# Token rows for the experts: an indirect transfer and transposes in place of one-hot products

## The chip, the cores and the metric

The kernel runs on one core of a Trainium2 chip. The metric is the device time of one execution in microseconds, as the median of several runs. Before the change it is 1413.23 us (three runs, 1409.88 to 1414.62).

## The reference, cut to what matters

The program is a trunk of two layers on 256 tokens of 1024 float32 features. Each layer has a mixer, followed by a channel mixer: a dense SwiGLU in the first layer, eight experts in the second. The change touches the experts only.

```python
def moe_ffn(h, w_router, w1, w3, w2):          # h: (1, 256, 1024), normalised
    t = h.reshape(-1, D)
    logits = (t @ w_router).astype(float32)     # 8 experts
    top_v, top_i = lax.top_k(logits, 2)
    gate = softmax(top_v)
    combine = sum(one_hot(top_i, 8) * gate[..., None], axis=1)
    out = zeros_like(t)
    for e in range(8):                          # w1, w3: 1024 x 3584, w2: 3584 x 1024
        out += combine[:, e:e+1] * ((silu(t @ w1[e]) * (t @ w3[e])) @ w2[e])
    return out
```

Only the tokens that chose an expert have a weight other than zero, so the kernel computes each expert on its own tokens alone.

## The kernel before, in words

**Steps.** After the router, the kernel runs one step per expert, j = 0 to 7. A step has room for 128 tokens; with the inputs at hand no expert has more, so there are eight steps (seven in a hardware loop, the last one written out). Each token that chose expert j has a slot number from 0 to 127.

**Precision.** Large products are made from fp32r halves. A weight tile is split into a high part (ScalarE copies it, `high13` and `high2`) and a low part (VectorE subtracts, `low13` and `low2`); the same is done with activations. Each product is then three fp32r products. The weights of the up projections (`moe_w1`, `moe_w3`) come in 28 chunks of 1 MB per expert through SyncE's queue into a ring of four tiles, those of the down projection (`moe_w2`) in 28 chunks of 512 KB through GpSimd's queue (`load_w2`, L546) into another ring of four. GpSimd issues down load i of a step when VectorE has made the low part of chunk i - 4.

**Gathering.** The rows of an expert's tokens must stand in `xsel_h` and `xsel_l` as 8 blocks, features on the partitions and slots in the columns. In `gather` (L1677) TensorE makes them: for each of 8 blocks of 128 features it multiplies the normalised tokens `xs` (two tiles of 128 tokens) by a matrix `onehot` (tokens by slots), in full fp32, which makes 16 products. They go to PSUM banks 2 and 3. ScalarE then copies each bank to `xsel_h` (`gathered_high`), and VectorE subtracts to make `xsel_l` (`gathered`, L1252). VectorE makes `onehot` from the slot numbers (`make_onehot`, L1216), for the next expert behind chunk 20. It is also transposed to `onehotT`, which `scatter` uses to bring an expert's output back to the tokens.

**Order of the work.** It is written out by hand for each engine, as a function `step` for TensorE (L1751), VectorE (L1298) and ScalarE (L850). On TensorE a step runs over the chunks c = 5 to 27: `up(j, c)` (12 products of 512 columns), then `down(j, c - 5)` (6 such products). Behind every fourth chunk, `turn` transposes a block of the expert's SwiGLU product (four transposes), which `turned_high` and `turned_low` copy and split. Then TensorE gathers for expert j + 1. The last five down blocks of expert j alternate with the first five up blocks of expert j + 1: up(j + 1, 0), down(j, 23), turn(j, 6), up(j + 1, 1), down(j, 24), and so on. VectorE at this place subtracts the gathered rows first, and then makes `product(j, 6)`, the last SwiGLU product of expert j. `up` waits for the low part of its weights, and for its first two chunks for the gathered rows. I call the place between chunk 27 and the next up block a boundary. There are seven.

GpSimd has hardly any arithmetic in this stage. Its program is the down loads, in order, 28 for each expert. The space `xT` (L187) holds the transposed x for the router, and is free after it.

Of the kernel before, what the change touches and what calls it, by code (L numbers as in the profile page):

```python
# [20 lines left out]
fp32 = mybir.dt.float32  # L21
fp32r = mybir.dt.float32r
i32 = mybir.dt.int32
# [5 lines left out]
P = 128  # L29
SEQ, D, L = 256, 1024, 2  # L30
NT = SEQ // P
# [5 lines left out]
DFF, DFE, E = 2752, 3584, 8  # L37
# [5 lines left out]
PASS = 128  # L43
NJ = E * (SEQ // PASS)
KH = KD // 2
R13, R2 = 4, 4
# [28 lines left out]
def trunk(nc, x, mix_norm_g, w_in, conv_w, conv_b, w_q, w_k, w_v, w_if, b_if, skip_m,  # L75
# [4 lines left out]
    with ctx:  # L80
        def sb(name, shape, dt=fp32):
            return ctx.enter_context(nc.sbuf_tensor(name, shape, dt))

        def sem(name):
            return ctx.enter_context(nc.semaphore(name))
# [109 lines left out]
        slot_of = carve(NJ * NT).rearrange("p (j t) -> p j t", t=NT)  # L195
        comb = carve((NJ + 1) * NT).rearrange("p (j t) -> p j t", t=NT)
        assert at[0] <= XT_AT
        top_i = sb("top_i", [P, NT, 8], u32)
        last_f = sb("last_f", [1, 2])
        last_ij = sb("last_ij", [1, 1], i32)  # L200
# [107 lines left out]
        tot_ps = sem("totals_in_psum")  # L308
        route_r = sem("routing_ready")
        oh_r = sem("onehot_ready")  # L310
        gx_ps = sem("gathered_in_psum")
        ohT_ps = sem("onehot_transposed")
        ohT_r = sem("onehotT_ready")
# [145 lines left out]
        def _(pool):  # L459
            links = [0]  # L460

            def link(ins):
# [15 lines left out]
                                    base=0, pattern=[[-1, H], [0, P]], channel_multiplier=1)  # L478
            nc.gpsimd.iota(slot_no[:], pattern=[[1, PASS]], base=0,
                           channel_multiplier=0, allow_small_or_imprecise_dtypes=True)  # L480
            nc.gpsimd.iota(expert_no[:], pattern=[[0, NT], [1, E]], base=0,
                           channel_multiplier=0, allow_small_or_imprecise_dtypes=True
                           ).then_inc(s_const, 1)
# [62 lines left out]
            def load_w2(j, e, i):  # L546

                n = w2_slot(W2_MOE + i, j)
                pool.dma_start(w2[n][:], moe_w2[0, bass.ds(e, 1), i * P:(i + 1) * P, :]  # L549
                               .rearrange("a p d -> p (a d)")).then_inc(w2_rdy[n], 16)  # L550
# [5 lines left out]
            pool.wait_ge(num_ps, L * H)  # L556
            pool.dma_start(gainb, ffn_norm_g[1:2, :].to_broadcast((P, D))).then_inc(s_gain, 16)
            rsqrt(3)
            for i in range(R2, N2):
                load_w2(0, 0, i)  # L560
            with pool.Fori(1, E) as e:
                for i in range(N2):
                    load_w2(e, e, i)
            pool.wait_ge(route_r, 1)
            last_step = pool.value_load(last_ij[0:1, 0:1], min_val=E - 1, max_val=NJ - 1)
            with pool.If(last_step >= E):
                with pool.Fori(0, E) as e:
                    for i in range(N2):
                        load_w2(e + E, e, i)
            with pool.Else():  # L570
                pool.nop()
            pool.wait_ge(var_r, 5)
# [4 lines left out]
        def _(act):  # L577
# [244 lines left out]
            for half in range(2):  # L822
                nc.scalar.activation(y_h[:, 4 * half:4 * half + 4], ones_pp[:].unsqueeze(1).to_broadcast((P, 4, P)),
                                     ACT.Copy, scale=0.0).then_inc(yh_r, 1)
            act.wait_ge(route_r, 1)
            last_step = act.value_load(last_ij[0:1, 0:1], min_val=E - 1, max_val=NJ - 1)

# [63 lines left out]
        def _(dve):  # L891
# [324 lines left out]
            def make_onehot(j):  # L1216

                for t in range(NT):
                    slots = slot_of[:, j, t:t + 1] if isinstance(j, int) else slot_of[:, bass.ds(j, 1), t]
                    ins = V.tensor_scalar(onehot[:, t], slot_no[:], slots, None, ALU.is_equal)  # L1220
                ins.then_inc(oh_r, 1)
# [76 lines left out]
            def step(j, last):  # L1298

                for c in range(LAG, N13):  # L1300
                    if c % 4 == 0:
                        product(j, c // 4 - 1)
                    if c % 4 == 1:
                        turned_low(j, c // 4 - 1)
                    if c == 8:
                        add_scattered(j, 0)
                    if c == 10:
                        add_scattered(j, 1)
                    if c + 1 < N13 or not last:
                        low13(j, W13_MOE + c + 1)  # L1310
                    low2(j, W2_MOE + c - LAG + 1)
                    if c == 20 and not last:
                        dve.wait_ge(ohT_ps, j + 1)
                        make_onehot(j + 1)
                if not last:
                    gathered(j + 1)
                for c in range(LAG):
                    if c == 0:
                        product(j, NB - 1)
                    if c == 1:  # L1320
                        turned_low(j, NB - 1)
                    if not last:
                        if c == 4:
                            product(j + 1, 0)
                        low13(j, W13_MOE + N13 + c + 1)
                    if c < 4 or not last:
                        low2(j, W2_MOE + N2 - LAG + c + 1)
                for half in range(2):
                    dve.wait_ge(yh_r, j * 2 + (half + 3))
                    ks = slice(4 * half, 4 * half + 4)  # L1330
                    ins = V.tensor_tensor(y_l[:, ks], pb[:, 4 + half, :].rearrange("p (k c) -> p k c", k=4),
                                          y_h[:, ks].bitcast(fp32), ALU.subtract)
                ins.then_inc(yl_r, 1)
# [18 lines left out]
        def _(pe):  # L1352
# [324 lines left out]
            def gather(j):  # L1677

                pe.wait_ge(oh_r, j + 1)
                for i in range(2):  # L1680
# [4 lines left out]
                                     start=t == 0, stop=t == NT - 1)  # L1685
                    ins.then_inc(gx_ps, 1)

            def scatter(j, t, bank=2):

                if t == 0:  # L1690
                    pe.wait_ge(yl_r, j + 1)
                    pe.wait_ge(ohT_r, j + 1)
                elif bank == 2:
                    pe.wait_ge(x_moe, j * NT + t)
                for half in range(2):
                    for i, y in enumerate((y_h, y_l)):
                        ins = mm(pb[:, bank + half, :], onehotT[:, t, :], y[:, 4 * half:4 * half + 4],  # L1697
                                 start=i == 0, stop=i == 1)
                ins.then_inc(sct_ps, 1)
# [51 lines left out]
            def step(j, last):  # L1751

                for c in range(LAG, N13):
                    if c == 6:
                        scatter(j, 0)
                    if c == 9:
                        scatter(j, 1)
                    up(j, c)
                    down(j, c - LAG)
                    if c == 17:  # L1760
                        for t in range(NT):
                            ins = nc.tensor.transpose(pb[:, 7, t * P:(t + 1) * P], onehot[:, t, :], ident[:])
                        ins.then_inc(ohT_ps, 1)
                    if c % 4 == 0:
                        turn(j, c // 4 - 1)
                if not last:
                    pe.wait_ge(x_moe, j * NT + NT)
                    gather(j + 1)
                for c in range(LAG):
                    if not last:  # L1770
                        up(j + 1, c)
                    down(j, N2 - LAG + c)
                    if c == 0:
                        turn(j, NB - 1)
                if not last:
                    turn(j + 1, 0)

# [27 lines left out]
```

## Time and profile before

| | |
|---|---|
| median of the runs | 1413.23 us |
| profiled execution, its own time | 1417.29 us |
| span of the profile | 1415.3 us |
| TensorE busy | 1387.9 us (98%) |
| VectorE busy | 1122.4 us (79%) |
| ScalarE busy | 909.3 us (64%) |
| GpSimd busy | 177.1 us (13%) |
| mean granted clock of TensorE | 0.986 |
| transfers over the span | 417.83 MB, 295 GB/s |
| up loads / down loads of the experts | 224 of 1024 KB / 224 of 512 KB |

The span is the time from the first to the last instruction of one profiled execution; its own time contains a little more around it. Busy times are shares of the span. Matmuls are pipelined, so a busy TensorE is not one at its peak. Idle time of an engine costs nothing while another one sets the pace. The granted clock is given as a fraction of 2.4 GHz, and has two levels, 1.00 and 0.50. In the rows PE is TensorE, DVE VectorE, ACT ScalarE and POOL GpSimd; L12 is line 12 of the kernel. An fp32 product leaves two records, an fp32 transpose one.

### The profile page before, as it was taken

The numbers are of one execution on the slowest core, as the hardware profiler recorded it, in microseconds if no ns is written. First come the engines' busy times: TensorE is split into PE (matmuls) and PEld (weight loads), VectorE is DVE, ScalarE is ACT, GpSimd is POOL, SyncE is SP. The second block draws the span as 40 slices with busy tenths as digits, with TensorE's granted clock in tenths as the row PEclk, the third lists the DMA queues.
The fourth block names the chain that finished last, engine by engine and source line by source line (L and its number), as shares of the span: only waits on it lengthen the run. The fifth ranks groups of instructions, "written<-read, shape, count | busy, mean of one in ns | idle before, by whom it ended". The sixth has DMA issues, their size and how long they took to land.

```text
span 1415.3 us, 19089 instructions
## 1 busy us (share of the span) xinstructions
PE 1387.9 (98%) x6460; PEld 1151.7 (81%) x6460; DVE 1122.4 (79%) x1063; ACT 909.3 (64%) x865; POOL 177.1 (13%) x301
## 2 busy tenths in 40 slices
PE   8999999999999999999999999999999999999995
PEld 6888888878888888888888888888888888888883
DVE  5676444557769879888988988898898889889885
ACT  5645344436466767677777777677677767767772
POOL 2311000002101111111111111111111111111110
PEclk9999999999989999999999999999999999999997
DMA  9248656542449999998999999899999989989992
GB/s 303 96 148 280 195 180 194 180 143 96 141 142 343 387 368 329 365 373 329 356 383 356 346 360 374 328 350 390 341 356 363 373 324 361 384 329 370 361 337 74
DMA packets 199582, 417.83 MB, mean 295 GB/s; under 512 B 13132, under 2 KB 39860, under 8 KB 199540
## 3 DMA queue, kind: packets, MB, share of 16 engines
q1 hardware_dynamic: 163844, 287.99, 57.8%
q0 software_dynamic: 35504, 129.25, 23.9%
q8 instruction: 24, 0.39, 0.1%
q14 instruction: 18, 0.15, 0.0%
q10 hardware_dynamic: 192, 0.05, 0.0%
HBM read 416.21 MB, written 1.05 MB: 295 GB/s over the span
## 4 chain that ended last, share of the span: by engine, by line
PE 95%; DVE 2%; issue 2%; POOL 1%; ACT 0%; DMA 0%; POOLq 0%; DVEq 0%; ACTq 0%
PE pb L1722 43%; PE pb L1743 21%; PE pb L1368 21%; PE pb L1683 2%; PE pb L1730 2%; PE pb L1697 1%; PE pb L1460 1%; PE pb L1472 1%; PE pb L1384 1%; POOL arena L529 1%; PE pb L1374 1%; DVE s13l L917 0%; PE pb L1590 0%; DMA prm<-in_ffn_norm_g 0%; PE pb L1662 0%
## 5 line engine op out<-in xcount | busy, mean ns | idle before, releaser
L917 DVE TENSOR_TENSOR s13l<-w,s13h 128x2048 fp32r<-128x2048 f32 x269 | 614.6, 2285 | 21.6 <-ACT s13h L591 15.6
L591 ACT ACTIVATE s13h<-w 128x2048 fp32r<-128x2048 f32 x269 | 513.4, 1915 | 35.1 <-DMA w<-in_moe_w 34.3
L1722 PE MATMUL pb<-s13h,hT_h 128*128 128x512 f32 x896 | 354.9, 396 | 0.0
L1722 PE MATMUL pb<-s13h,hT_l 128*128 128x512 f32 x896 | 349.3, 390 | 0.0
L1722 PE MATMUL pb<-s13l,hT_h 128*128 128x512 f32 x896 | 348.8, 389 | 0.0
L923 DVE TENSOR_TENSOR s2l<-w,s2h 128x1024 fp32r<-128x1024 f32 x246 | 299.9, 1219 | 13.6 <-PE pb L1368 12.1
L598 ACT ACTIVATE s2h<-w 128x1024 fp32r<-128x1024 f32 x246 | 257.5, 1053 | 7.7 <-DMA w<-in_moe_w 7.6
L549 POOL DMA_DIRECT2D w<-in_moe_w x224 | 118.9, 531 | 899.3 <-DVE s2l L923 886.5
L1722 PEld LDWEIGHTS pb<-s13h,hT_l 128*128 128x128 f32 x896 | 168.1, 188 | 35.8
L1722 PEld LDWEIGHTS pb<-s13h,hT_h 128*128 128x128 f32 x896 | 168.3, 188 | 33.5 <-DVE s13l L917 0.5
L1722 PEld LDWEIGHTS pb<-s13l,hT_h 128*128 128x128 f32 x896 | 168.4, 188 | 33.2
L1368 PE MATMUL pb<-s13h,hT_h 128*128 128x512 f32 (+1 forms) x368 | 148.7, 404 | 4.2 <-DVE s13l L951 1.7
L840 ACT ACTIVATE gT_h<-pb 128x512 fp32r<-128x512 f32 x56 | 33.6, 601 | 177.2 <-PE pb L1730 177.2
L1368 PE MATMUL pb<-s13h,hT_l 128*128 128x512 f32 (+1 forms) x368 | 144.7, 393 | 0.0
L1368 PE MATMUL pb<-s13l,hT_h 128*128 128x512 f32 (+1 forms) x368 | 144.4, 392 | 0.0
L1743 PE MATMUL pb<-s2h,gT_h 128*128 128x512 f32 x448 | 138.1, 390 | 1.5 <-DVE gT_l L1289 1.5
L1743 PE MATMUL pb<-s2h,gT_l 128*128 128x512 f32 x448 | 138.2, 390 | 0.0
L1743 PE MATMUL pb<-s2l,gT_h 128*128 128x512 f32 x448 | 137.9, 389 | 0.0
L1743 PEld LDWEIGHTS pb<-s2h,gT_h 128*128 128x128 f32 x448 | 83.9, 188 | 19.5 <-issue 1.7
L1743 PEld LDWEIGHTS pb<-s2l,gT_h 128*128 128x128 f32 x448 | 84.1, 188 | 17.5
L1743 PEld LDWEIGHTS pb<-s2h,gT_l 128*128 128x128 f32 x448 | 84.1, 188 | 17.5
L1289 DVE TENSOR_TENSOR gT_l<-pb,gT_h 128x512 fp32r<-128x512 f32 x56 | 38.7, 690 | 73.6 <-ACT gT_h L840 73.6
(234 smaller groups left out, 1148.9 us busy)
## 6 DMA issues: line engine op xcount, KB each, us to landing
w<-in_moe_w SPq DMA_DIRECT2D x224, 1024.0 KB
w<-in_moe_w POOLq DMA_DIRECT2D x224, 512.0 KB, 6.6
w<-in_dense_w SPq DMA_DIRECT2D x40, 512.0 KB
w<-in_w_in SPq DMA_DIRECT2D x15, 1024.0 KB
w<-in_dense_w POOLq DMA_DIRECT2D x21, 512.0 KB, 5.3
w<-in_w_out SPq DMA_DIRECT2D x8, 1024.0 KB
w<-in_dense_w SPq DMA_DIRECT2D x4, 384.0 KB
x_sb<-in_x SPq DMA_DIRECT2D x2, 512.0 KB, 4.9
```

The lines of the kernel that those rows point to most:

```text
L549: pool.dma_start(w2[n][:], moe_w2[0, bass.ds(e, 1), i * P:(i + 1) * P, :] .rearrange("a p d -> p (a d)")).then_inc(w2_rdy[n], 16)
L591: nc.scalar.activation(s13h[:, n % HI], w13_wide[n % R13], ACT.Copy).then_inc(w13_hi, 1)
L598: nc.scalar.activation(s2h[:, m % HI], w2[m % R2][:], ACT.Copy).then_inc(w2_hi, 1)
L840: nc.scalar.activation(eT_h, pb[:, 6, :].rearrange("p (b s) -> p b s", b=4), ACT.Copy).then_inc(gTh_r, 1)
L917: V.tensor_tensor(s13l[:, n % LO], w13_wide[n % R13], s13h[:, n % HI].bitcast(fp32), ALU.subtract).then_inc(w13_lo, 1)
L923: V.tensor_tensor(s2l[:, m % LO], w2[m % R2][:], s2h[:, m % HI].bitcast(fp32), ALU.subtract).then_inc(w2_lo, 1)
L1289: V.tensor_tensor(eT_l, pb[:, 6, :].rearrange("p (b s) -> p b s", b=4), eT_h.bitcast(fp32), ALU.subtract).then_inc(egT_r, 1)
L1368: ins = mm(out, x[a], w[b], start=start and i == 0, stop=stop and i == 2)
L1683: ins = mm(pb[:, 2 + i, (k % 4) * PASS:(k % 4 + 1) * PASS], xs[:, t, k * P:(k + 1) * P], onehot[:, t, :], start=t == 0, stop=t == NT - 1)
L1722: ins = mm(pb[:, q // 2, :], y[:, x, :], v[:, k, :], start=x == 0 and i == 0, stop=x == KD - 1 and i == 2)
L1730: ins = nc.tensor.transpose(pb[:, 6, i * P:(i + 1) * P], m_g[:, i * P:(i + 1) * P], ident[:])
L1743: ins = mm(pb[:, 4 + half, :], g[:, m % 4, :], w[:, half * 512:(half + 1) * 512], start=m == 0 and i == 0, stop=m == N2 - 1 and i == 2)
```

## The change

Once the tokens are normalised, ScalarE's queue stores them as a table `x_rows` in device memory (two transfers of 512 KB). For each of the experts 1 to 7, TensorE multiplies the one-hot columns by a column of token numbers (two fp32 products with one column, behind chunk 22). This gives for each of the 128 slots the number of its token, or zero for an empty slot. VectorE copies the numbers to `token_at` as integers. GpSimd issues, behind down load 25, an indirect transfer of 128 rows of 4 KB from the table into `xg`, a part of the space of `xT`. TensorE transposes the eight blocks of `xg` into PSUM banks 2 and 3, where the products stood. Expert 0 is still gathered by products. At the boundary TensorE runs down(j, 23) ahead of up(j + 1, 0), and VectorE makes the last product ahead of the gathered rows' low parts. GpSimd waits for the stored table before its fifth down load of expert 0. The last expert's loads are taken out of GpSimd's loop.

```diff
--- before.py
+++ after.py
@@ -195,6 +195,10 @@
         slot_of = carve(NJ * NT).rearrange("p (j t) -> p j t", t=NT)
         comb = carve((NJ + 1) * NT).rearrange("p (j t) -> p j t", t=NT)
         assert at[0] <= XT_AT
+        x_rows = nc.dram_tensor("x_rows", (SEQ, D), fp32, kind="Internal").ap()
+        xg = xT.rearrange("p k s -> p (k s)")[:, 0:D]
+        token_no = sb("token_no", [P, NT])
+        token_at = sb("token_at", [P, 1], i32)
         top_i = sb("top_i", [P, NT, 8], u32)
         last_f = sb("last_f", [1, 2])
         last_ij = sb("last_ij", [1, 1], i32)
@@ -308,6 +312,10 @@
         tot_ps = sem("totals_in_psum")
         route_r = sem("routing_ready")
         oh_r = sem("onehot_ready")
+        s_rows = sem("normalised_rows_stored")
+        ix_ps = sem("token_numbers_in_psum")
+        ix_r = sem("token_numbers_ready")
+        s_xg = sem("rows_gathered")
         gx_ps = sem("gathered_in_psum")
         ohT_ps = sem("onehot_transposed")
         ohT_r = sem("onehotT_ready")
@@ -478,6 +486,8 @@
                                     base=0, pattern=[[-1, H], [0, P]], channel_multiplier=1)
             nc.gpsimd.iota(slot_no[:], pattern=[[1, PASS]], base=0,
                            channel_multiplier=0, allow_small_or_imprecise_dtypes=True)
+            nc.gpsimd.iota(token_no[:], pattern=[[P, NT]], base=0,
+                           channel_multiplier=1, allow_small_or_imprecise_dtypes=True)
             nc.gpsimd.iota(expert_no[:], pattern=[[0, NT], [1, E]], base=0,
                            channel_multiplier=0, allow_small_or_imprecise_dtypes=True
                            ).then_inc(s_const, 1)
@@ -556,17 +566,34 @@
             pool.wait_ge(num_ps, L * H)
             pool.dma_start(gainb, ffn_norm_g[1:2, :].to_broadcast((P, D))).then_inc(s_gain, 16)
             rsqrt(3)
-            for i in range(R2, N2):
-                load_w2(0, 0, i)
-            with pool.Fori(1, E) as e:
-                for i in range(N2):
-                    load_w2(e, e, i)
+            def gather_rows():
+
+                pool.indirect_dma_start(out=xg, out_offset=None, in_=x_rows,
+                                        in_offset=bass.IndirectOffsetOnAxis(ap=token_at[:, 0:1], axis=0)
+                                        ).then_inc(s_xg, 16)
+
+            def load_down(j, e, first=0, gather=True):
+
+                for i in range(first, N2):
+                    if gather and i == 25:
+                        pool.wait_ge(ix_r, j + 1)
+                    load_w2(j, e, i)
+                    if gather and i == 25:
+                        gather_rows()
+
+            pool.wait_ge(s_rows, 16 * NT)
+            load_down(0, 0, first=R2)
+            with pool.Fori(1, E - 1) as e:
+                load_down(e, e)
+            load_down(E - 1, E - 1, gather=False)
             pool.wait_ge(route_r, 1)
             last_step = pool.value_load(last_ij[0:1, 0:1], min_val=E - 1, max_val=NJ - 1)
             with pool.If(last_step >= E):
-                with pool.Fori(0, E) as e:
-                    for i in range(N2):
-                        load_w2(e + E, e, i)
+                pool.wait_ge(ix_r, E)
+                gather_rows()
+                with pool.Fori(0, E - 1) as e:
+                    load_down(e + E, e)
+                load_down(2 * E - 1, E - 1, gather=False)
             with pool.Else():
                 pool.nop()
             pool.wait_ge(var_r, 5)
@@ -822,6 +849,10 @@
             for half in range(2):
                 nc.scalar.activation(y_h[:, 4 * half:4 * half + 4], ones_pp[:].unsqueeze(1).to_broadcast((P, 4, P)),
                                      ACT.Copy, scale=0.0).then_inc(yh_r, 1)
+            act.wait_ge(xs_a, 1)
+            act.wait_ge(xs_d, 1)
+            for t in range(NT):
+                act.dma_start(x_rows[t * P:(t + 1) * P, :], xs[:, t, :]).then_inc(s_rows, 16)
             act.wait_ge(route_r, 1)
             last_step = act.value_load(last_ij[0:1, 0:1], min_val=E - 1, max_val=NJ - 1)
 
@@ -1312,11 +1343,13 @@
                     if c == 20 and not last:
                         dve.wait_ge(ohT_ps, j + 1)
                         make_onehot(j + 1)
+                    if c == 23 and not last:
+                        dve.wait_ge(ix_ps, j + 1)
+                        V.tensor_copy(token_at[:], pb[:, 7, 2 * P:2 * P + 1]).then_inc(ix_r, 1)
+                product(j, NB - 1)
                 if not last:
                     gathered(j + 1)
                 for c in range(LAG):
-                    if c == 0:
-                        product(j, NB - 1)
                     if c == 1:
                         turned_low(j, NB - 1)
                     if not last:
@@ -1685,6 +1718,15 @@
                                      start=t == 0, stop=t == NT - 1)
                     ins.then_inc(gx_ps, 1)
 
+            def turn_rows(j):
+
+                pe.wait_ge(s_xg, 16 * j)
+                for i in range(2):
+                    for k in range(4 * i, 4 * i + 4):
+                        ins = nc.tensor.transpose(pb[:, 2 + i, (k % 4) * PASS:(k % 4 + 1) * PASS],
+                                                  xg[:, k * P:(k + 1) * P], ident[:])
+                    ins.then_inc(gx_ps, 1)
+
             def scatter(j, t, bank=2):
 
                 if t == 0:
@@ -1763,15 +1805,24 @@
                         ins.then_inc(ohT_ps, 1)
                     if c % 4 == 0:
                         turn(j, c // 4 - 1)
+                    if c == 22 and not last:
+                        pe.wait_ge(oh_r, j + 2)
+                        for t in range(NT):
+                            ins = mm(pb[:, 7, 2 * P:2 * P + 1], onehot[:, t, :], token_no[:, t:t + 1],
+                                     start=t == 0, stop=t == NT - 1)
+                        ins.then_inc(ix_ps, 1)
                 if not last:
                     pe.wait_ge(x_moe, j * NT + NT)
-                    gather(j + 1)
+                    turn_rows(j + 1)
                 for c in range(LAG):
+                    if c == 0:
+                        down(j, N2 - LAG)
                     if not last:
                         up(j + 1, c)
-                    down(j, N2 - LAG + c)
                     if c == 0:
                         turn(j, NB - 1)
+                    else:
+                        down(j, N2 - LAG + c)
                 if not last:
                     turn(j + 1, 0)
```

## Rows read from the trace of the kernel before

**Rows 1.** The page, shares of the chain that ended last, by engine.

```profile
PE 95%; DVE 2%; issue 2%; POOL 1%; ACT 0%; DMA 0%; POOLq 0%; DVEq 0%; ACTq 0%
```

**Rows 2.** Busy time by stretch: length, engines, PE clock, DMA share, GB/s.

```profile
771.57:894.82 123.25, 123.25 (x576) 102.59 (x576) 108.07 (x80) 87.68 (x75) 14.85 (x29) 1.00 0.97 357
400.00:410.00 10.00, 10.00 (x51) 9.93 (x51) 6.74 (x33) 7.93 (x7) 0.00 (x0) 0.50 0.01 2
490.00:500.00 10.00, 10.00 (x48) 8.28 (x47) 8.03 (x9) 5.42 (x6) 1.06 (x2) 1.00 1.04 399
777.00:779.00 2.00, 2.00 (x10) 1.64 (x9) 2.00 (x2) 1.53 (x2) 0.00 (x0) 1.00 0.07 27
```

**Rows 3.** The chain in order of time: start us, us, what.

```profile
758.86 0.44 PE pb L1730 x4
...
770.21 1.36 PE pb L1743 x6
771.57 3.57 PE pb L1683 x32
775.14 2.74 PE pb L1722 x12
```

**Rows 4.** The chain, around the routing of the tokens.

```profile
404.54 0.43 PE pb L1669 x2
```

**Rows 5.** Timeline around one boundary: start, us, what [idle before, releaser].

```profile
759.96 0.69 DVE L1289 TENSOR_TENSOR gT_l<-pb,gT_h 128x512 fp32r<-128x512 f32 x1 [2.15 <-ACT gT_h L840]
...
762.77 1.22 DVE L923 TENSOR_TENSOR s2l<-w,s2h 128x1024 fp32r<-128x1024 f32 x1
...
764.63 0.53 POOL L549 DMA_DIRECT2D w<-in_moe_w  x1 [5.65 <-DVE s2l L923]
...
767.97 0.53 POOL L549 DMA_DIRECT2D w<-in_moe_w  x1 [2.81 <-DVE s2l L923]
...
773.39 0.60 ACT L813 ACTIVATE hT_h<-pb 128x512 fp32r<-128x512 f32 x1 [3.74 <-PE pb L1683]
774.02 0.69 DVE L1257 TENSOR_TENSOR hT_l<-pb,hT_h 128x512 fp32r<-128x512 f32 x1 [3.36 <-ACT hT_h L813]
...
777.01 2.29 DVE L917 TENSOR_TENSOR s13l<-w,s13h 128x2048 fp32r<-128x2048 f32 x1
```

**Rows 6.** Issues at 764, 887, 286, 288 us: KB each, us to landing.

```profile
w<-in_moe_w POOLq DMA_DIRECT2D x1, 512.0 KB, 6.1
...
w<-in_moe_w POOLq DMA_DIRECT2D x1, 512.0 KB, 5.4
...
w<-in_moe_w POOLq DMA_DIRECT2D x1, 512.0 KB, 5.2
...
w<-in_moe_w POOLq DMA_DIRECT2D x1, 512.0 KB, 4.8
```

**Rows 7.** Timeline of GpSimd, two loads issued close together.

```profile
286.27 0.54 POOL L549 DMA_DIRECT2D w<-in_moe_w  x1 [11.56 <-DVE s2l L923]
288.96 0.54 POOL L549 DMA_DIRECT2D w<-in_moe_w  x1 [2.14 <-DVE s2l L923]
```

**Rows 8.** The page, DMA issues: the stores of the output.

```profile
out<-x_sb SPq DMA_DIRECT2D x2, 512.0 KB, 2.7
```

**Rows 9.** Timeline of TensorE, behind two idle times.

```profile
289.14 0.47 PE L1368 MATMUL pb<-s2h,gT_h 128*128 128x512 f32 x1 [1.81 <-DVE gT_l L1171]
...
1391.04 0.72 PE L1743 MATMUL pb<-s2h,gT_h 128*128 128x512 f32 x2 [1.49 <-DVE gT_l L1289]
```

**Rows 10.** Busy time by stretch, behind the same two idle times.

```profile
292.00:294.00 2.00, 2.00 (x6) 1.16 (x5) 0.90 (x2) 0.00 (x0) 0.00 (x0) 0.50 0.47 186
1391.00:1394.00 3.00, 2.96 (x12) 2.17 (x12) 2.27 (x2) 1.08 (x2) 0.00 (x0) 1.00 0.00 0
```

**Rows 11.** The chain, two stretches in which the clock fell.

```profile
289.14 7.46 PE pb L1368 x18
...
350.66 6.39 PE pb L1368 x20
```

## The prediction

> **What bounds the kernel now.** I read the shares of the chain first, then busy time by stretch, then the chain and the timeline around one expert boundary, since that is where the change works. In the chain's shares TensorE holds 95% of the span [rows 1]. In the expert stage the step from 771.57 to 894.82 us lasts 123.25 us, TensorE is busy for all of it at full clock, and VectorE is busy for 108.07 and ScalarE for 87.68 [rows 2]. So inside a step no other engine and no transfer is late by the time TensorE wants it, and a step is as long as TensorE's own list of instructions. That gives two questions. How many microseconds leave that list, and does the new transfer arrive before TensorE comes to it?
>
> **The products that go.** The gather for the next expert is one piece of the chain, 3.57 us for 32 records (16 full fp32 products, two records each), between the six down products that end at 771.57 and the next up products at 775.14 [rows 3]. There are seven such boundaries. The eighth gather, for expert 0, stays.
>
> **The transposes that come.** Eight 128 x 128 transposes take their place. The four transposes of the expert product are the same operation on the same shape and take 0.44 us of the chain [rows 3], so eight take 0.88 us. The boundary is shorter by 3.57 - 0.88 = 2.69 us.
>
> **The token numbers.** Two fp32 products per step, one-hot columns by a single column of token numbers, are four records. The nearest row is a product of the same stationary size with 8 columns: 0.43 us for two records [rows 4], at the clock of 0.50 of that stretch [rows 2]. At full clock this is 0.108 us a record, 0.43 us for the four. The lower end is nothing, the upper end 0.86, the price at half clock. They stand behind the 23rd chunk of the up projection, and their one-hot columns are made two chunks before, so I give them no wait. What is left to gain is 2.69 - 0.43 = 2.26 us a boundary, 15.8 us in all.
>
> **The copy of the numbers, and VectorE.** One copy of a single column from PSUM on VectorE has no row; it lies between 0 and the 0.69 us of a subtraction of 512 columns [rows 5], and I take 0.2, as it is one column. It stands ahead of the product and the low parts of chunk 25 onward, but at 759.96 VectorE had idled 2.15 us for ScalarE [rows 5], and that swallows it. Without that idle time it would cost its 0.2 us, 1.4 us over seven boundaries.
>
> **The new order at the boundary.** The last SiLU product of an expert goes ahead of the low parts of the gathered rows on VectorE, and one block of down products goes ahead of the first up block on TensorE. Before, VectorE sat idle 3.36 us until 774.02 [rows 5], so the product fits there. After the transposes the chain is ScalarE copy 0.60, VectorE subtraction 0.69 for the first half [rows 5]. The down block that now lies over it takes 1.36 us [rows 3], and the first half of the transposes is done 0.44 us before the second, so 1.80 us of TensorE work cover 1.29 us plus handover. The new order is worth nothing by itself; without it about 0.9 us a boundary would be bare. VectorE's next low part started at 777.01 [rows 5]. Its predecessors now end earlier, so this one is not later. I put the reordering at 0, with ends of -0.3 and +0.5 a boundary.
>
> **The transfer: is it late?** This decides the case. GpSimd issues the gather right behind down-weight load 25 of the step. That load was issued at 764.63, held until then by the low part that VectorE made from 762.77, and takes 0.53 us to issue [rows 5]. So the gather can be issued at 765.16 at the earliest, and TensorE comes to it at 771.57, 6.94 us after load 25 was issued. Both points hang on TensorE's own pace (VectorE's low part follows TensorE's transposes at 758.86 through ScalarE), so shortening the boundary doesn't change their distance. No row shows an indirect transfer. The bounds are these. A load at this very place lands 5.4 to 6.1 us after its issue [rows 6]. If the gather, of the same 512 KB, did the same from 765.16, it would land at 770.6 to 771.3, in time. But it stands in the same queue behind load 25. The pair of loads issued at 286.27 and 288.96 [rows 7] landed 5.2 and 4.8 us after issue [rows 6], at 291.47 and 293.76, so the second came 2.29 us behind the first. With this distance the gather lands 7.7 to 8.4 us after load 25's issue, against the 6.94 that it has, and TensorE waits 0.8 to 1.5 us. The upper end of the unknown is an indirect issue that takes 2 us more than a plain one on GpSimd (about the 2.81 us that GpSimd idles before the next load [rows 5], beyond which that load is late as well), which makes the wait 3.5 us. I take the queued pair, the nearest row, and 1.1 us of wait. What waits behind it on TensorE is everything. The others get the time as slack.
>
> The Trainium skill (DMA: Bandwidth & Descriptors, Anatomy of one DMA) prices a transfer issued from GpSimd at about 2.0 us plus its bytes over 436 GB/s, 3.2 us here as an estimate. By that the gather would be down long before TensorE and the sum would be 15.8 us. The trace disagrees for this stage (5.4 to 6.1 us for the same bytes [rows 6]), since the engines are shared with the other weights, and the measurement decides.
>
> **The rest.** GpSimd's room before the next load is 2.81 us [rows 5], so later down-weight loads don't slip unless the indirect issue is longer. The table in memory costs two 512 KB stores from ScalarE's queue, issued once the first gathered rows are through. A store of that size landed in 2.7 us [rows 8], transfers were nearly absent from 400 to 410 (share 0.01 [rows 2]), and GpSimd's first load that waits for the table isn't due before the first low part of the down weights, some microseconds later. I put it at 0, with an upper end of 2 us, once. The 512 KB more per step come in a stage whose transfer engines still idle behind the boundary (share 0.07 at 777 to 779 [rows 2]). Cost 0.
>
> **Sum.** A boundary changes by -3.57 + 0.88 + 0.43 + 1.1 = -1.16 us, seven of them by -8.1 us. The profiled execution took 1417.3 us (span 1415.3), so its like would take 1409.2. It lies 4.1 us over the median of the runs, 1413.2, so the forecast is **1405.1 us**.
>
> **Rivals.** *A, the gather is in time.* If plain and queued transfers overlap fully, the wait is 0 and the whole 15.8 us are gained, 1397.4 us. For it: load 25 and the gather together are 1 MB, and landings at this place are the short ones. Against: the pair of rows 6.
>
> *B, late, and the clock falls.* If the wait passes about 2 us, the time lost is more than the wait. TensorE idled 1.81 us before 289.14 and 1.49 us before 1391.04 [rows 9]; the granted clock was 0.50 at 292 to 294 after the first and 1.00 at 1391 to 1394 after the second [rows 10]. Twelve products take 2.74 us at full clock [rows 3]. In a stretch with a fall 20 took 6.39 us, 1.8 us lost, and from 289.14 on 18 took 7.46 us, 3.4 us lost [rows 11]. With a wait of 2.3 us and the cheaper fall, a boundary changes by -2.26 + 2.3 + 1.8 = +1.84 us, seven by +12.9 us, 1426.1 us. It decides from a wait of about 1.8 us, that is, if the indirect issue on GpSimd takes 0.7 us more than I allow. For it: all seven boundaries run the same code in the same order, so what happens at one can happen at all. Against: it takes a landing 1.2 us later than the pair suggests.
>
> *C, late, without a fall.* A wait of 2.3 us alone eats the gain: -2.26 + 2.3, 1413.5 us, no change.
>
> *D, the transfers become the bound.* A step moves 28 x (1024 + 512) KB = 44.04 MB, at 357 GB/s and a share of 0.97 [rows 2]. If this rate is all that there is, 512 KB (0.52 MB) more make a step 123.25 x 44.56 / 44.04 = 124.7 us, +1.45 us, seven +10.2 us, 1423.4 us. Against it stands the stretch 490 to 500 at 399 GB/s and the idle engines at 777 [rows 2]. The Trainium skill (DMA: Bandwidth & Descriptors, Bandwidth) puts a core's share of its memory at about 358 GB/s, which speaks for D; the 399 GB/s of the trace speak against it as a ceiling here.
>
> **How the numbers follow.** My forecast (wait of 0.4 to 1.7 us) 0.42, A 0.24, B 0.14, C 0.12, D 0.08. The likeliest's own range is 1400 to 1410. About 0.3% (4.2 us) is what can be told from no change here: faster is under 1409.0, which takes a wait under 1.7 us, slower over 1417.5. Faster 0.62 (nearly all of the forecast and A, less the part where the terms at 0 aren't), slower 0.21 (B, D's bulk, a little of C), same 0.17. The range takes in A and C and reaches into D: 1396 to 1421.
>
> **What would show it.** Right: in the chain each boundary has about 0.9 us of transposes and a wait of TensorE for the gather near 1 us, seven times; the four token records lie at 0.43; steps last 122.1 us; the indirect issue on GpSimd takes under 1.5 us. A: no wait of TensorE at the transposes, steps of 121.0 us. B: a granted clock under 1.00 in the expert stage and products at nearly twice their time behind the boundary. C: waits of over 2 us with the clock at 1.00. D: ScalarE's waits for weights grow and TensorE waits for low parts in the middle of steps. The forecast is wrong if the steps are not equally shortened, if TensorE waits for VectorE at the first up block, or if time goes at 410 to 450 us.

## The result

The changed kernel takes 1417.54 us (median of 20 runs, 1413.74 to 1421.46), the kernel before in the same session 1411.37 us (20 runs, 1409.55 to 1414.62). The ratio is 1.0039, with a 95% interval of 1.0030 to 1.0048: slower by some 6 us, where I had forecast faster by 8.

What TensorE waited for in the changed kernel, longest first (engine, line, who ended the wait: us in total, times, longest):

```profile
PE pb L1726 <- DMA arena<-x_rows,token_at: 18.1, 7, 3.6
PE pb L1407 <- POOL expert_no L491: 4.0, 1, 4.0
```

Before, no such wait stood in an expert step, since TensorE was busy for all of its 123.25 us [rows 2]. Now it waits at each of the seven boundaries for the gathered rows, 2.6 us on average. The shares of the chain say the same, and answer to [rows 1]:

```profile
PE 87%; DMA 4%; issue 3%; DVE 2%; ACT 2%; POOL 1%; POOLq 0%; DVEq 0%; ACTq 0%
```

GpSimd and the boundary in the timeline of the changed kernel, the place of [rows 5]:

```profile
761.93 0.53 POOL L559 DMA_DIRECT2D w<-in_moe_w  x1 [5.83 <-DVE s2l L954]
...
762.76 1.59 POOL L571 DMA_INDIRECT arena<-x_rows,token_at  x1 [0.31 <-issue]
...
765.28 0.54 POOL L559 DMA_DIRECT2D w<-in_moe_w  x1 [0.92 <-DVE s2l L954]
...
771.61 1.09 PE L1726 MATMUL pb<-ident,arena 128*128 128x128 f32 x8 [2.73 <-DMA arena<-x_rows,token_at]
```

Load 25 is issued at 761.93 and TensorE wants the rows at 771.61 - 2.73 = 768.88, 6.95 us later. I had 6.94. But the indirect issue starts 0.31 us after the plain one has ended and takes 1.59 us, and the rows land late. The seven gathers of the changed kernel (median us from the start of the issue to landing):

```profile
arena<-x_rows,token_at POOLq DMA_INDIRECT x7, 8.6
```

The chain at two boundaries, the first with the clock at full speed, the second with a fall. Both answer to [rows 3]:

```profile
762.76 8.80 DMA arena<-x_rows,token_at
...
771.61 1.09 PE pb L1726 x8
772.70 1.39 PE pb L1785 x6
774.09 2.73 PE pb L1764 x12
```

```profile
637.90 8.00 DMA arena<-x_rows,token_at
...
645.95 1.09 PE pb L1726 x8
647.04 2.51 PE pb L1785 x6
649.55 3.22 PE pb L1764 x12
```

The same eight transposes, six and twelve products take 1.09 + 1.39 + 2.73 = 5.21 us at the first and 6.82 us at the second. The busy time by stretch shows why (length, engines, granted clock, DMA share, GB/s):

```profile
646.00:650.00 4.00, 4.00 (x16) 3.35 (x17) 2.73 (x3) 3.36 (x4) 0.00 (x0) 0.62 1.03 410
772.00:776.00 4.00, 4.00 (x23) 3.38 (x22) 3.07 (x3) 3.70 (x4) 0.00 (x0) 1.00 0.94 371
```

Behind four of the seven waits (at 646, 895, 1022 and 1148 us) the clock falls to half, and each fall costs 1.6 us. The length of the wait alone doesn't tell which: the four were 1.92, 2.48, 3.60 and 2.74 us long, the three without a fall (at 523, 772 and 1273 us) 2.45, 2.73 and 2.16 us.

The spans of the two profiled executions, 1415.3 and 1417.9 us, differ by only 2.6 us, partly because the clock also falls at places ahead of the experts that the change doesn't touch. From 250 to 300 us, for example, the granted clock was 0.93 before and 1.00 after. The expert products begin at 412.13 before, and at 406.72 after (first line: before):

```profile
412.13 14.07 PE pb L1722 x60
...
406.72 5.55 PE pb L1764 x24
```

So the changed kernel's profiled execution has a lead of 5.4 us ahead of the stage, and that is luck: two runs below with the same code there fell to 0.93 as well (`e6_kept_busy`, `e12_pause_behind_load_25`). From the first expert product to its end it is 8.0 us longer than the one before. I therefore compare steps with steps, and medians with medians.

### The profile page after: what moved, and what is told of

It reads as the page before. It is cut to its first block, busy times and chain, and to the rows that moved or that the text cites. A ratio compares the mean times of both kernels' runs of the same rounds, so it can differ in the third digit from the quotient of the medians.

```text
span 1417.9 us, 18756 instructions
## 1 busy us (share of the span) xinstructions
PE 1375.0 (97%) x6320; PEld 1136.7 (80%) x6320; DVE 1123.5 (79%) x1070; ACT 906.4 (64%) x865; POOL 188.0 (13%) x309
## 4 chain that ended last, share of the span: by engine, by line
PE 87%; DMA 4%; issue 3%; DVE 2%; ACT 2%; POOL 1%; POOLq 0%; DVEq 0%; ACTq 0%
PE pb L1764 39%; PE pb L1401 20%; PE pb L1785 19%; DMA arena<-x_rows,token_at 4%; PE pb L1772 2%; PE pb L1739 1%; DVE s2l L954 1%; ACT s13h L618 1%; PE pb L1493 1%; PE pb L1505 1%; PE pb L1407 1%; ACT s2h L625 1%; PE pb L1726 1%; POOL arena L539 1%; PE pb L1417 1%
```

## The experiments

All ratios are to the kernel before, run beside it. The edits are shortened, and are made to the changed kernel where nothing else is said.

**The gather one load earlier.**

```diff
-                    if gather and i == 25:          (both places)
+                    if gather and i == 24:
```

> The changed kernel with one edit: GpSimd issues the gather behind down load 24 of the step, not behind load 25, about 6.4 us earlier. Theory L (the change is slower only because the gathered rows land 2.6 us after TensorE wants them, 18.1 us over seven boundaries, and the clock falls behind four of these waits): the rows now land about 3.5 us ahead of TensorE, no wait at the transposes, granted clock 1.00 in the expert stage, steps of about 121.0 us, ratio to the kernel before 0.989 (about -15.8 us). Rival O (the additions or the new order have a cost of their own, such as the 512 KB more per step or the stores of the table): the wait is gone, but steps stay over 122.5 us and ScalarE waits longer for weights; ratio 0.995 or more.

Ratio 0.9883 (0.9864 to 0.9901), 1394.46 us against 1411.46. No wait for the rows is left in the stage. The chain at a boundary, the timeline of GpSimd, and two whole steps:

```profile
640.04 1.36 PE pb L1785 x6
641.40 0.87 PE pb L1726 x8
642.27 1.40 PE pb L1785 x6
643.67 2.75 PE pb L1764 x12
```

```profile
628.10 0.53 POOL L559 DMA_DIRECT2D w<-in_moe_w  x1 [3.74 <-DVE s2l L954]
628.93 0.99 POOL L571 DMA_INDIRECT arena<-x_rows,token_at  x1 [0.30 <-issue]
```

```profile
519.94:641.01 121.07, 121.07 (x556) 100.28 (x554) 108.20 (x82) 87.73 (x75) 15.55 (x29) 1.00 1.00 368
641.01:762.12 121.11, 121.11 (x555) 100.31 (x554) 108.22 (x82) 87.37 (x75) 15.78 (x29) 1.00 1.00 368
```

The gather lands 7.0 us (median) after an issue at 628.93, at about 636, and TensorE wants it at 641.40. Steps are 121.1 us long with TensorE busy throughout. Everything that the change removes and adds but the wait is in this number, and it is what rival A was priced at. Rival O falls: the stores and the 512 KB more have no cost of their own. ScalarE does wait longer for the up weights here (29.1 us against 23.7 from 520 to 1270 us), but TensorE waits for nothing in these steps. This kernel beats both.

**Load 25 cut to 16 rows.**

```diff
-                pool.dma_start(w2[n][:], moe_w2[..., i * P:(i + 1) * P, :] ...)
+                r = 16 if i == 25 else P
+                pool.dma_start(w2[n][0:r], moe_w2[..., i * P:i * P + r, :] ...)
```

> The changed kernel, but down load 25 of each step brings 16 of its 128 rows, so that the gather has nearly nothing ahead of it in GpSimd's queue (part of the weights is left out). Theory Q (the gather is late since it queues behind load 25): it lands in 6.0 to 6.5 us after its issue instead of 8.6, the wait of TensorE falls from 2.6 to about 0.3 us, ratio about 0.991. Theory I (the indirect issue itself and the making of its descriptors are the cost): it still takes 8 us or more, wait of 2 us or more, ratio 1.000 or more.

Ratio 0.9968 (0.9956 to 0.9981). Transfer and wait of TensorE:

```profile
arena<-x_rows,token_at POOLq DMA_INDIRECT x7, 7.5
```

```profile
PE pb L1727 <- DMA arena<-x_rows,token_at: 10.5, 7, 2.1
```

It lands 1.1 us sooner after its issue, and the waits shrink by 7.6 us in all, 1.1 us each. Both theories named too extreme a number: the queue is part of the lateness, and 1.5 us a boundary remain without it.

**A plain transfer in its place.**

```diff
-                pool.indirect_dma_start(out=xg, out_offset=None, in_=x_rows, in_offset=...)
+                pool.dma_start(xg, x_rows[0:P, :])
```

> The changed kernel with a plain transfer of the table's first 128 rows at the place of the indirect one (so the rows are not the experts' own), everything else kept, load 25 ahead of it. Theory I (indirect issue is the cost): GpSimd's issue takes 0.53 us instead of 1.62, the rows land 7.2 to 7.8 us after their issue, which is the pair's 2.3 us behind load 25, and TensorE waits 1.0 to 1.5 us; no or few falls of the clock; ratio 0.995 to 0.998. Theory Q (queueing alone): it lands as late as the indirect one, 8.6 us after its issue, wait over 2 us, ratio 1.000 or more.

Ratio 0.9919 (0.9897 to 0.9941), better than either expected.

```profile
arena<-x_rows POOLq DMA_DIRECT2D x7, 512.0 KB, 6.8
```

```profile
PE pb L1724 <- DMA arena<-x_rows: 5.2, 6, 2.0
```

A plain transfer of the same size, in the same queue behind the same load, costs 5.2 us of waits over the stage, and the indirect one 18.1. The indirect form, with the rows that it names, costs 12.9 us, 1.8 us a boundary. This is the largest single piece.

**The new order alone**, with the gather still made of products (on the kernel before):

```diff
+                product(j, NB - 1)
                 if not last:
                     gathered(j + 1)              (VectorE; TensorE: down(j, 23) ahead of up(j + 1, 0))
-                    if c == 0:
-                        product(j, NB - 1)
```

> The kernel before, with the new order at the boundary alone: a down block ahead of the first up block on TensorE, the last product ahead of the gathered rows on VectorE. The gather is still made of products. Theory L says that the order costs and brings nothing: steps of 123.2 us, ratio 1.000 (0.998 to 1.002). Rival: the order has a price, 0.3 us or more a boundary, ratio over 1.002, with TensorE waiting for a low part.

Ratio 0.9999 (0.9988 to 1.0010), and a step of the same length as in [rows 2]:

```profile
525.00:648.25 123.25, 123.25 (x576) 102.64 (x576) 108.14 (x80) 87.85 (x75) 14.66 (x28) 1.00 0.98 358
```

**The old order with the early gather.**

```diff
-                    if gather and i == 25:          (both places)
+                    if gather and i == 24:
                 (and the order of TensorE and VectorE at the boundary as before)
```

> Gather behind load 24 as in the fastest one so far, but the order at the boundary as before: TensorE goes to the first up block straight after the transposes, VectorE makes the last product behind the gathered rows. By the prediction's own step the copies of 0.60 and 0.69 us lie bare: TensorE waits about 0.9 us for the gathered rows' low part at each boundary and perhaps for the next weights' low part, steps of 122.0 us, ratio 0.9925 to 0.994. Rival (the order is worth nothing with transposes either): steps of 121.1 us, ratio 0.988.

Ratio 0.9926 (0.9910 to 0.9942). The chain at a boundary:

```profile
642.88 0.45 PE pb L1727 x4
643.33 0.02 issue
643.36 0.61 ACT hT_h L840
643.96 0.02 issue
643.99 0.70 DVE hT_l L1288
644.69 0.12 issue
644.81 3.01 PE pb L1765 x12
```

After the first four transposes the chain goes through ScalarE's copy and VectorE's subtraction, with TensorE idle for 1.1 us of it. A boundary lasts 122.4 - 121.1 = 1.3 us longer. The order is worth nothing with products and 1.3 us a boundary with transposes.

**All indices different.**

```diff
-                        V.tensor_copy(token_at[:], pb[:, 7, 2 * P:2 * P + 1])
+                        V.tensor_copy(token_at[:], token_no[:, 0:1])
```

> The changed kernel, gather behind load 25, but the indices given to the transfer are 0 to 127, all different, in place of the expert's token numbers, whose empty slots all name row 0 (so the rows are not the experts' own). Rival R (reading one row of the table again and again slows the transfer): it lands in about 8.0 us instead of 8.6, near the plain one's 6.8 plus the 1.1 us longer issue, TensorE waits under 2.1 us a boundary, ratio 0.998 to 1.000. Theory I (the making of the descriptors is the cost, whatever they name): 8.6 us, wait 2.6 us, ratio 1.004 as the changed kernel.

Ratio 1.0018 (0.9999 to 1.0036). The issue keeps its 1.61 us, but

```profile
arena<-x_rows,token_at POOLq DMA_INDIRECT x7, 8.0
```

```profile
PE pb L1726 <- DMA arena<-x_rows,token_at: 13.1, 7, 2.1
```

The rows land 0.6 us sooner and the waits lose 5.0 us, 0.7 us each. The interval of the ratio touches that of the changed kernel, so the verdict rests on the waits. Reading row 0 for every empty slot costs about 0.7 us a boundary, if it is the repeats that do it: the rows 0 to 127 are also read in order here, and no run separates the two. I had not thought of it in the prediction.

**TensorE kept busy ahead of the wait.**

```diff
+                for i in range(8):
+                    mm(pb[:, 7, 3 * P:4 * P], ident[:], ones_pp[:], start=True, stop=True)
                 pe.wait_ge(s_xg, 16 * j)
```

> The changed kernel, gather behind load 25, but TensorE runs eight small fp32 products (16 records of 128 columns, about 1.8 us) ahead of its wait for the rows, into a part of PSUM that nothing reads. Theory C (part of the loss is the clock that falls behind the long waits, four of seven boundaries, about 1.9 us each): the rows land at the same time, the rest of the wait is about 0.8 us, no fall of the clock in the expert stage, about 7 to 8 us faster than the changed kernel: ratio 0.998 to 0.999. Rival (the waits alone are the loss): same time as the changed kernel, 1.004.

Ratio 0.9996 (0.9987 to 1.0005). A stretch of six steps, and what is left of the wait:

```profile
526.00:1268.00 742.00, 738.78 (x3420) 612.90 (x3420) 649.21 (x486) 526.15 (x450) 98.69 (x174) 1.00 0.98 360
```

```profile
PE pb L1728 <- DMA arena<-x_rows,token_at: 4.5, 7, 1.1
```

The rows land 8.4 us after their issue, hardly sooner, but the clock is 1.00 throughout, and the six steps last 123.7 us in the mean where those of the changed kernel lasted 125.0. In the ratios the kernel gains 0.0043, 6 us, from useless work alone. That is the price of the falls, 4 x 1.6 us by the profile.

**The gather one load later.**

```diff
-                    if gather and i == 25:
+                    if gather and i == 26:          (behind load 26; the wait for the numbers stays)
```

> The changed kernel with the gather one load later, behind load 26, 3.3 us later. Theory L (each microsecond of lateness is one of TensorE's wait, plus falls of the clock): the wait grows from 2.6 to about 5.9 us at each boundary, the clock falls at all seven, ratio 1.022 to 1.026. Rival (later in the step the transfer engines are freer, so that the rows land sooner after their issue): wait about 5 us. The issue on GpSimd tells whether the 1.62 us belong to the place behind load 25 alone (then 1.0 us here) or to every place late in the step.

Ratio 1.0278 (1.0261 to 1.0295).

```profile
PE pb L1726 <- DMA arena<-x_rows,token_at: 41.2, 7, 6.5
```

5.9 us a boundary, 3.3 us more than in the changed kernel, for an issue 3.3 us later: nothing behind TensorE's wait takes a part of it back. Steps lasted 128.2 to 129.7 us, 1.2 to 2.7 us more than 121.1 + 5.9; the clock fell at the boundaries. The issue took 1.6 us here too, and 2.0 at the first boundary, so load 25 just ahead of it isn't the cause. The ratio lies a little over the range that I gave.

**Why the indirect issue takes 1.6 us here and 1.0 us one load earlier.** Four runs. The first put 40 empty instructions ahead of it:

```diff
                     if gather and i == 24:
+                        for _ in range(40):
+                            pool.nop()
                         gather_rows()
```

> Gather behind load 24, with 40 empty instructions of GpSimd ahead of its issue, so that it is issued while VectorE works on the weights and not while it idles. Theory V (an indirect issue takes 1.6 us beside a busy VectorE and 1.0 us beside an idle one): the issue takes about 1.6 us here too, against 1.00 us without the delay; the rows still land in time, ratio 0.988. Rival (it is load 25 in the queue, or something else of the later place, that made it 1.6 us): the issue stays at 1.0 us.

Ratio 0.9863 (0.9844 to 0.9883), and the issue came no later than without them, so the run says nothing on its cause. The next used real arithmetic:

```diff
                     if gather and i == 24:
+                        nc.gpsimd.tensor_tensor(pool_fill, ones4, ones4, ALU.mult)
                         gather_rows()
```

> The 40 empty instructions of the last try did not move the issue. Here GpSimd multiplies 128 x 512 numbers that nothing reads (about 1.4 us) between load 24 and the gather, so that the gather is issued beside VectorE's work on the weights. Theory V (an indirect issue is slower beside a busy VectorE): the issue takes about 1.6 us, against 1.00 us straight behind load 24, where VectorE idles. Rival (the place behind load 25, with its transfers in flight, made it 1.6 us): it stays at 1.0 us. The rows still land before TensorE wants them, so the ratio stays at 0.988 in either case.

Ratio 0.9870 (0.9839 to 0.9901). The issue started at 628.97, beside a short subtraction read from PSUM, and took 1.01 us; the long subtraction began at 629.50, so only the last 0.5 us of the issue lay beside it. The same filler behind load 25 of the changed kernel:

> The changed kernel, gather behind load 25, with the multiplication of 128 x 512 numbers on GpSimd (1.05 us, nothing reads them) between the load and the gather. If the 1.62 us of the issue come from following a load too closely at this place, it takes 1.0 us here and the rows land only about 0.4 us later than in the changed kernel. If they belong to the place, it stays at 1.6 us and the wait of TensorE grows by about 0.9 us to 3.5 us.

1432.46 us, a single run. Waits of 25.1 us in all, 3.6 each. Here the filler took 1.92 us in place of 1.05, and the issue 1.81:

```profile
643.51 1.92 POOL L587 TENSOR_TENSOR arena<-ones_pp 128x512 f32<-128x512 f32 x1
645.60 1.81 POOL L573 DMA_INDIRECT arena<-x_rows,token_at  x1 [0.17 <-issue]
```

```profile
642.25 2.29 DVE L954 TENSOR_TENSOR s13l<-w,s13h 128x2048 fp32r<-128x2048 f32 x1
644.45 2.07 DVE L960 TENSOR_TENSOR s2l<-w,s2h 128x1024 fp32r<-128x1024 f32 x1
```

So not the issue alone is slow at this place, but GpSimd's arithmetic too. And VectorE pays as well: its subtraction behind the filler takes 2.07 us where it takes 1.22 elsewhere. That turned the question back to VectorE, and the last run put two fillers behind load 24:

> With one multiplication on GpSimd between load 24 and the gather, the issue began while VectorE worked on a short piece read from PSUM, and only its last 0.5 us lay beside the long subtractions of the weights; it took 1.0 us. Behind load 25 the same multiplication took 1.92 us in place of 1.05, and the issue 1.81. So here two multiplications stand between load 24 and the gather, which puts the whole issue beside VectorE's long subtractions. Theory V (GpSimd is slower beside these subtractions, in its arithmetic and in making the descriptors alike): the second multiplication takes about 1.9 us and the issue 1.6 to 1.8 us. Rival (the place behind load 25 or later is slow for another reason): 1.05 and 1.0 us. The rows still land in time, ratio 0.988.

Ratio 0.9882 (0.9846 to 0.9919). The timeline of GpSimd and VectorE:

```profile
628.69 1.05 POOL L589 TENSOR_TENSOR arena<-ones_pp 128x512 f32<-128x512 f32 x1
628.83 0.69 DVE L1328 TENSOR_TENSOR gT_l<-pb,gT_h 128x512 fp32r<-128x512 f32 x1 [2.33 <-ACT gT_h L879]
629.44 2.45 DVE L956 TENSOR_TENSOR s13l<-w,s13h 128x2048 fp32r<-128x2048 f32 x1
629.90 2.89 POOL L574 DMA_INDIRECT arena<-x_rows,token_at  x1 [0.17 <-issue]
```

With the issue wholly beside the subtraction of the weights it takes 2.89 us in the mean of all seven, against 1.00 beside an idle VectorE. It ends at 632.79, 0.9 us after the subtraction that runs until 631.89. In the changed kernel the subtraction beside it ends at 763.50 and the issue at 764.35, 0.85 us later:

```profile
761.21 2.29 DVE L948 TENSOR_TENSOR s13l<-w,s13h 128x2048 fp32r<-128x2048 f32 x1
```

My expectation for the second filler failed: it began beside the subtraction read from PSUM, ahead of the long one, and stayed at 1.05 us. Of the VectorE work seen here, only the subtractions with both operands in SBUF hold GpSimd up. Plain loads do not feel it. Load 25 was issued at 761.93 in the middle of the same subtraction, in 0.53 us. The Trainium skill (SBUF — State Buffer, SBUF: two separate sides) says that VectorE with two SBUF inputs and a GpSimd operation that reads SBUF take one shared port pair by turns, each for a whole instruction. The trace agrees, with GpSimd's filler at 1.92 us for 1.05 and VectorE's subtraction at 2.07 for 1.22. The indices lie in SBUF, and the indirect issue waits the subtraction out. That reading them is what makes the difference between the two forms is argued here, not shown by a run.

## Why the prediction was wrong, point by point

- **What bounds the kernel** held: with the rows in time, 2.15 us less of TensorE's list is 2.15 us less of a step (123.25 to 121.1).
- **Products, transposes and token numbers** held within 0.1 us. The transposes cost 0.87 and about 0.04 more behind them. The token numbers were 0.43 by my sum and about 0.5 by the chain of the changed kernel: 0.34 for the four records, and 0.17 on the up block behind them (2.89 us where others take 2.72).

```profile
622.63 0.34 PE pb L1811 x4
622.97 2.89 PE pb L1764 x12
```

- **The copy and the new order.** The copy of the numbers took 0.15 us (I had 0.2) and was hidden. The order costs nothing, as forecast, and what it covers was sized at 0.9 us and measured at 1.3. Of this, 1.06 us are TensorE's wait for the low part, where I had left out the handovers; where the rest goes no run shows.
- **The distance** between load 25 and TensorE's wish, 6.94 us, and that it doesn't change, held to 0.01 us at the boundary shown.
- **The transfer is where it failed.** I took the landing of a queued pair of plain loads and 1.1 us of wait. For a plain transfer this was a fair price, 5.2 us measured over the stage where 7.7 had been forecast, but in part by luck. The two loads of my pair were issued 2.69 us apart, so their landings 2.29 us apart don't show what standing right behind another transfer costs. In the run with the plain transfer, load 25 and the rows were issued at 758.20 and 758.72 and landed 5.6 and 6.8 us later, 1.7 us apart. The transfer of the change is indirect, and the term measured 2.6 us a boundary, above what the row used for it could say. The runs take the extra 1.8 us apart. The issue takes 1.1 us longer than a plain one (1.62 against 0.53), of which 0.6 us are VectorE's subtraction beside it; a gap of 0.3 us stands ahead of it; and repeated rows cost 0.7 us. These sum to 2.1, a little over the 1.8. I had the possibility in the bounds, as an issue up to 2 us longer, but set the value at the plain row. "The nearest row" shared size and queue, and differed in kind. What the Trainium skill says of the shared port pair (SBUF — State Buffer, SBUF: two separate sides) bore on this change, and I did not weigh it. In the sum, 7 x 1.1 = 7.7 us of waits became 18.1, and the falls of the clock, which it had at nothing, cost 4 x 1.6 = 6.4 us. Together they are more than the 15 us that left TensorE's list.
- **Rival B** was the right mechanism with 0.14. Wait 2.6 us (I had 2.3), fall 1.6 us (1.8), at four of seven boundaries and not at all. The sum by its parts is 7 x -2.15 + 18.1 + 4 x 1.6 = +9.4 us for the profiled execution. Its six steps between the first boundary and the last take 750.0 us against 739.5, 10.5 more, where the same parts give 9.2 for that stretch. The medians differ by 6 us. Executions differ in how often the clock falls, in the stage and ahead of it, and I have not split this rest.
- **My threshold** "faster needs a wait under 1.7 us" was right in kind. With 1.5 us (load 25 cut) the kernel was 0.3% faster, with 1.9 us (different rows) 0.2% slower, though the interval of the latter reaches down to no change.
- **Rival D** falls. The early kernel moves 368 GB/s over whole steps at a share of 1.00, where the kernel before moved 357 [rows 2]. Taken as a ceiling, the 358 GB/s of the Trainium skill (DMA: Bandwidth & Descriptors, Bandwidth) would have allowed no step under 124.5 us (an estimate, 44.56 MB at that rate), and steps of 121.1 us were measured.
- **The rest** at 0 held: nothing is lost by the stores, or at 410 to 450 us.

## What to carry to other kernels

When a computed operand is replaced by a transfer, the gain is in the list of the busy engine, and the risk in the one distance between the earliest issue and the wish. Measure that distance from the trace, and give an operation of a kind that the trace doesn't show more room than its nearest relative took: here one load earlier turned +6 us into -17 us. A wait of 1.9 to 3.6 us on TensorE can cost 1.6 us more than itself through the clock, and a copy chain that products used to hide lies bare when they become transposes.

## What the runs showed of the hardware that I had not expected

- GpSimd's indirect issue of 128 rows: 1.00 us beside an idle VectorE, 1.6 to 2.0 us when it meets the later part of a subtraction with two SBUF operands, 2.9 us when it starts near the beginning of one. A plain issue beside the same subtractions took 0.53 us.
- From issue to landing of 512 KB beside the weights: 6.8 us plain, 8.6 us indirect, 8.0 us indirect with all rows different and in order (each behind load 25).
- GpSimd's arithmetic and VectorE's subtractions held each other up: 1.92 us in place of 1.05, and 2.07 in place of 1.22.
- Forty empty instructions on GpSimd did not delay what stood behind them by anything that the trace shows.
- Useless products before a wait gave 6 us back over a kernel of 1412 us.
